# Output projection of a decoder step: the samples' columns of its operands split on chip, and the operand loads in another order

**Profile.** The page is one execution under the profiler, slowest core; times in us unless marked ns, Lnnn a source line. Parts: engine busy times, 40 slices in busy tenths (PEclk is TensorE's granted clock), DMA queues, the critical chain, the costliest instruction groups (busy, mean ns, idle before and its releaser), DMA issues.

```text
span 1855.0 us, 26573 instructions
## 1 busy us (share of the span) xinstructions
PE 1745.8 (94%) x10546; PEld 1619.8 (87%) x10546; DVE 966.2 (52%) x1574; ACT 570.5 (31%) x856; POOL 236.4 (13%) x236
## 2 busy tenths in 40 slices
PE   5999989998999999999999999899988799999996
PEld 4899989987999999999999999766655699999996
DVE  6511167667876665657565656564565321111465
ACT  6311245551122210121111111276674212212443
POOL 5300000013000001214151610020003000000021
PEclk8999999999999999999999999999999899999998
DMA  7142333213322223232332322443457632122485
GB/s 245 35 123 78 80 81 91 70 54 89 87 74 78 70 69 111 69 132 69 113 99 70 121 92 93 112 112 86 115 171 246 249 95 69 57 64 61 142 254 189
DMA packets 252785, 200.07 MB, mean 108 GB/s; under 512 B 25425, under 2 KB 233929, under 8 KB 249992
## 3 DMA queue, kind: packets, MB, share of 16 engines
q1 hardware_dynamic: 236785, 146.12, 28.1%
q10 hardware_dynamic: 10590, 38.79, 5.5%
q0 software_dynamic: 5312, 13.83, 2.4%
HBM read 156.24 MB, written 42.90 MB: 107 GB/s over the span
## 4 chain that ended last, share of the span: by engine, by line
PE 80%; DVE 5%; ACT 4%; issue 4%; DMA 3%; SPq 2%; POOLq 0%; POOL 0%; ACTq 0%; DVEq 0%
PE ps L375 49%; PE ps L1926 18%; PE ps L1840 4%; PE ps L1695 3%; PE ps L1826 2%; ACT pts L1096 1%; PE ps L1860 1%; PE ps L1775 1%; DMA qraw<-proj_scratch 1%; PE ps L1980 1%; DVE wlo L345 1%; DVE alo L1249 1%; DMA orow<-mix_scratch 1%; DVE xt L1269 1%; DVE score L1357 1%
## 5 line engine op out<-in xcount | busy, mean ns | idle before, releaser
L345 DVE TENSOR_TENSOR wlo<-wraw,whi 128x1024 fp32r<-128x1024 f32 x152 | 194.9, 1283 | 632.7 <-ACT whi L336 632.4
L375 PE MATMUL ps<-ahi,whi 128*128 128x344 f32 (+3 forms) x1984 | 441.5, 326 | 5.7 <-ACT stage L576 2.9
L375 PE MATMUL ps<-ahi,wlo 128*128 128x344 f32 (+3 forms) x1984 | 438.7, 324 | 0.0
L375 PE MATMUL ps<-alo,whi 128*128 128x344 f32 (+3 forms) x1984 | 437.6, 324 | 0.0
L375 PEld LDWEIGHTS ps<-ahi,whi 128*128 128x128 f32 x1984 | 339.0, 189 | 12.0 <-ACT stage L576 4.4
L375 PEld LDWEIGHTS ps<-alo,whi 128*128 128x128 f32 x1984 | 339.5, 189 | 0.0
L375 PEld LDWEIGHTS ps<-ahi,wlo 128*128 128x128 f32 x1984 | 339.3, 189 | 0.0
L1926 PE MATMUL ps<-oparts,whi 128*128 128x376 f32 (+1 forms) x1536 | 322.3, 324 | 8.9 <-DVE oparts L1499 8.9
L336 ACT ACTIVATE whi<-wraw 128x1024 fp32r<-128x1024 f32 x152 | 160.9, 1059 | 473.1 <-PE ps L375 316.7
L1926 PEld LDWEIGHTS ps<-oparts,whi 128*128 128x128 f32 x1536 | 261.0, 189 | 10.7 <-DVE oparts L1499 6.7
L1926 PE MATMUL ps<-oparts,wlo 128*128 128x376 f32 (+1 forms) x768 | 204.7, 321 | 0.0
(11 more groups left out here) (222 smaller groups left out, 1626.7 us busy)
## 6 DMA issues: line engine op xcount, KB each, us to landing
wraw<-w_in SPq DMA_DIRECT2D x88, 512.0 KB, 3.8
wraw<-w_out SPq DMA_DIRECT2D x64, 512.0 KB, 4.7
proj_scratch<-stage ACTq DMA_DIRECT2D x36, 524.0 KB, 2.7
orow<-mix_scratch SPq DMA_DIRECT2D x16, 524.0 KB, 5.9
xt<-x_prompt SPq DMA_DIRECT2D x7, 1024.0 KB, 5.9
qraw<-proj_scratch SPq DMA_DIRECT2D x24, 256.0 KB, 4.5
fh<-x_prompt SPq DMA_DIRECT2D x5, 1024.0 KB, 8.8
y_prompt<-fh ACTq DMA_DIRECT2D x5, 1024.0 KB, 5.1
```

Source lines behind the costliest of these rows:

```text
L345: nc.vector.tensor_tensor(lo[:, s, :, 0:width], wraw[:, 2 * p + s, :, 0:width], hi[:, s, :, 0:width].bitcast(F32), ALU.subtract).then_inc( ...
L375: last = nc.tensor.matmul(ps[0:width, 3 * pair(n) + c, 0:tn], w[:, s, k, 0:width], m[:, a, t0:t0 + tn], start=(a == 0 and w is hi and m is ...
```

**Old kernel.**

| what | before |
|---|---|
| time, median of 3 | 1860.92 us |
| profiled execution, its own time | 1856.96 us |
| its span | 1855.0 us |
| TensorE busy | 1745.8 us (94%) |
| VectorE busy | 966.2 us (52%) |
| ScalarE busy | 570.5 us (31%) |
| GpSimd busy | 236.4 us (13%) |
| DMA, mean over the span | 108 GB/s |
| share of the chain that ended last: TensorE, VectorE, ScalarE, DMA | 80%, 5%, 4%, 3% |

**Computes.**

```python
u, z_pool, q, k, v, z_attn, qi, ki, wi = split(rmsnorm(h, norm_g) @ w_in)
o_pool = pool_branch(u, z_pool)               # windowed means, a linear map, a scale, * silu(z_pool): 1024 channels
o_attn = top-256 attention over the keys that the indexer (qi, ki, wi) picks, with ALiBi
         # prompt rows: the prompt's keys; sample rows: cache_k, cache_v through page_table, and the new key
h = h + concatenate([o_pool, o_attn * silu(z_attn)]) @ w_out      # 2048 channels in, 2048 out
y = rmsnorm(h, final_norm_g)                  # prompt rows without the meta rows, and the sample rows
```

**Patch.** The operands are loaded in another order. For operands 8 to 15 only the 1040 prompt columns pass through the scratch; the samples' eight columns are split from osamp by one instruction on ScalarE and one on VectorE, and are awaited before unit 16, which uses them. The loads of operands no longer wait for the samples' result. x for row tiles 3 to 5 is loaded behind the operands and no longer between them. The second halves of the values of samples 3, 6 and 7 are fetched by GpSimd's queue as soon as the narrow attention units begin. TensorE takes operands 3 to 6 of the order ahead of the transposes of the samples' result, and the rest behind them; units after the first take the operands in natural order.

```diff
--- before.py
+++ after.py
@@ -267,7 +267,7 @@
                      "kvtok_kept0", "kvtok_kept1", "kv_out", "kv_turned", "gated", "o_stored0", "o_stored1",
                      "pv_mm", "vnew_in", "sv_used", "so_copied", "so_turned", "ck_in0", "ck_in1", "cv_in0", "cv_in1", "cv0_in4",
                      "cv0_in5", "cv0_in6", "cv0_in7", "cv1_in4", "cv1_in5", "cv1_in6", "cv1_in7",
-                     "sgated", "os_stored", "o_in0", "o_in1", "o_in2", "o_in3", "o_hi", "o_lo",
+                     "sgated", "os_hi", "os_lo", "o_in0", "o_in1", "o_in2", "o_in3", "o_hi", "o_lo",
                      "xb_in0", "xb_in1", "h_added", "h_turned", "squared", "fx_in",
                      "fg_in", "hg_made", "f_scale", "f_act", "f_rms", "f_sqrt", "f_done", "y_out0", "y_out1",
                      "ak_hi", "ak_lo", "knew_kept", "aqk", "aq_hi", "aq_lo", "p_turned", "pt_copied", "amax", "aexp",
@@ -612,7 +612,11 @@
         sptnew = osb[0:1, 0, 0, :]
         WIDE = sum(KVH for i in ATILES if i > NARROW)
         EARLY_VALUES = (3, 6, 7)
-        OPERAND_ORDER = [2, 3, 0, 1] + list(range(4, KT))
+        OPERAND_ORDER = [2, 3, 0, 1, 4, 5, 6, 11, 12, 7, 8, 9, 13, 14, 15, 10]
+
+        def width_of(k):
+
+            return T if k < POOLW // 128 else L
 
         def sample_out(b):
             at = 32 * (b % 4)
@@ -772,7 +776,11 @@
             def load_operand(n):
 
                 k = OPERAND_ORDER[n]
-                sp.dma_start(orow[:, 3 - n % 4, :], mixt[128 * k:128 * k + 128, :]).then_inc(S[f"o_in{n % 4}"], 16)
+                if n == OPERAND_ORDER.index(11):
+                    for p in range(2):
+                        sp.wait_ge(S[f"o_stored{p}"], 16 * len(AUNITS[p::2]))
+                w = width_of(k)
+                sp.dma_start(orow[:, 3 - n % 4, 0:w], mixt[128 * k:128 * k + 128, 0:w]).then_inc(S[f"o_in{n % 4}"], 16)
 
             load_q(0)
             load_q(1)
@@ -837,20 +845,12 @@
                 for r0, n, src in x_parts(t):
                     sp.dma_start(fh6[r0:r0 + n, t, :], src).then_inc(S["fx_in"], 16)
 
-            for k in range(6, KT):
-                if k == POOLW // 128:
-                    with nc.allow_non_contiguous_dma(reason="32-byte rows"):
-                        sp.wait_ge(S["sgated"], 1)
-                        sp.dma_start(mixt[POOLW:D, L:T].rearrange("(h p) t -> p h t", p=128), osamp[:, :, :]
-                                     ).then_inc(S["os_stored"], 16)
-                    sp.wait_ge(S["os_stored"], 16)
-                    for p in range(2):
-                        sp.wait_ge(S[f"o_stored{p}"], 16 * len(AUNITS[p::2]))
-                sp.wait_ge(S["o_lo"], k - 3)
-                load_operand(k)
-                if k in (11, 13, 15):
-                    load_early_x(3 + (k - 11) // 2)
-
+            for n in range(6, KT):
+                sp.wait_ge(S["o_lo"], n - 3)
+                load_operand(n)
+            sp.wait_ge(S["os_lo"], 1)
+            for t in range(3, 6):
+                load_early_x(t)
             sp.wait_ge(S["o_lo"], KT)
             for t in range(3):
                 load_early_x(t)
@@ -1118,7 +1118,9 @@
             def operand_hi(n):
 
                 act.wait_ge(S[f"o_in{n % 4}"], 16 * (n // 4 + 1))
-                nc.scalar.activation(ohi[:, OPERAND_ORDER[n], :], orow[:, 3 - n % 4, :], ACT.Copy).then_inc(S["o_hi"], 1)
+                k = OPERAND_ORDER[n]
+                w = width_of(k)
+                nc.scalar.activation(ohi[:, k, 0:w], orow[:, 3 - n % 4, 0:w], ACT.Copy).then_inc(S["o_hi"], 1)
 
 
             for m in range(0, NSAMP * KVH, 2):
@@ -1150,11 +1152,13 @@
                 nc.scalar.activation(sout[:, half, :], ps[:, 5 + half, 0:KVH * HD], ACT.Copy, scale=sfold[:, 2:3]
                                      ).then_inc(S["so_copied"], 1)
                 if half == 0:
-                    for n in (4, 5, 6):
+                    for n in range(4, 8):
                         operand_hi(n)
-
-            act.wait_ge(S["so_turned"], 1)
-            for n in range(7, KT):
+            for n in range(8, 13):
+                operand_hi(n)
+            act.wait_ge(S["sgated"], 1)
+            nc.scalar.activation(ohi[:, POOLW // 128:KT, L:T], osamp[:, :, :], ACT.Copy).then_inc(S["os_hi"], 1)
+            for n in range(13, KT):
                 operand_hi(n)
 
             def out_evacuate(u):
@@ -1496,7 +1500,8 @@
             def operand_lo(n):
                 k = OPERAND_ORDER[n]
                 dve.wait_ge(S["o_hi"], n + 1)
-                nc.vector.tensor_tensor(olo[:, k, :], orow[:, 3 - n % 4, :], ohi[:, k, :].bitcast(F32),
+                w = width_of(k)
+                nc.vector.tensor_tensor(olo[:, k, 0:w], orow[:, 3 - n % 4, 0:w], ohi[:, k, 0:w].bitcast(F32),
                                         ALU.subtract).then_inc(S["o_lo"], 1)
 
             for m in range(1, NSAMP * KVH, 2):
@@ -1519,7 +1524,7 @@
             dve.wait_ge(S["sp_turned"], 1)
             nc.vector.tensor_copy(spt[:, 4:NPAGES, :], ps[:, 4, :].rearrange("p (j r) -> p j r", r=128)
                                   ).then_inc(S["spt_copied1"], 1)
-            for n in range(3, 7):
+            for n in range(3, 10):
                 operand_lo(n)
             dve.wait_ge(S["so_turned"], 1)
             for half in range(2):
@@ -1532,8 +1537,12 @@
                                                    turned[:, :, x0:x0 + 4],
                                                    zsamp[:, heads, mates].rearrange("p h b -> p b h"), ALU.mult)
             last.then_inc(S["sgated"], 1)
-
-            for n in range(7, KT):
+            for n in range(10, 13):
+                operand_lo(n)
+            dve.wait_ge(S["os_hi"], 1)
+            nc.vector.tensor_tensor(olo[:, POOLW // 128:KT, L:T], osamp[:, :, :],
+                                    ohi[:, POOLW // 128:KT, L:T].bitcast(F32), ALU.subtract).then_inc(S["os_lo"], 1)
+            for n in range(13, KT):
                 operand_lo(n)
             chain(nc.vector.memset(fst[:, :, :], 0.0))
 
@@ -1917,7 +1926,7 @@
 
             def multiply(u, n0):
 
-                n, a = B_OUT + u, OPERAND_ORDER[n0]
+                n, a = B_OUT + u, OPERAND_ORDER[n0] if u == 0 else n0
                 s, k = divmod(a, HALF)
                 if u == 0:
                     pe.wait_ge(S["o_lo"], n0 + 1)
@@ -1928,7 +1937,7 @@
                 return last
 
             pe.wait_ge(S["evac"], before(B_OUT) + 1)
-            pe.wait_ge(S["w_lo"], 2 * B_OUT + 1)
+            pe.wait_ge(S["w_lo"], 2 * B_OUT + 2)
             multiply(0, 0)
             multiply(0, 1)
             pe.wait_ge(S["sexp"], 1)
@@ -1957,6 +1966,8 @@
                     last = nc.tensor.matmul(sample_out(j + 4 * half), sptnew[:, 32 * j:32 * j + 32],
                                             (vnew0, vnew1)[half][0:1, 256 * j:256 * j + 256], start=False, stop=True)
                 last.then_inc(S["sv_used"], 1)
+            for n0 in range(3, 7):
+                multiply(0, n0)
             pe.wait_ge(S["so_copied"], 2)
             for half in range(2):
                 for g in range(KVH):
@@ -1981,15 +1992,22 @@
                                                stage[:, parity(n), o:o + c], ident)
                 last.then_inc(S["h_turned"], 1)
 
-            for u in range(UNITS):
+            for n0 in range(7, KT):
+                last = multiply(0, n0)
+                if n0 in (OPERAND_ORDER.index(7), KT - 1):
+                    last.then_inc(S["w_used"], 1)
+
+            for u in range(1, UNITS):
                 n = B_OUT + u
                 pe.wait_ge(S["evac"], before(n) + 1)
+                if u == NOUT:
+                    pe.wait_ge(S["os_lo"], 1)
                 for s in range(2):
                     pe.wait_ge(S["w_lo"], 2 * n + s + 1)
-                    if s and u:
+                    if s:
                         turn_h(u - 1)
-                    for n0 in range(s * HALF if u or s else 3, (s + 1) * HALF):
-                        last = multiply(u, n0)
+                    for a in range(s * HALF, (s + 1) * HALF):
+                        last = multiply(u, a)
                     last.then_inc(S["w_used"], 1)
             turn_h(UNITS - 1)
 
@@ -2075,8 +2093,11 @@
             pool.wait_ge(S["pages_in"], 16)
             for b in range(NSAMP):
                 load_keys(pool, b, 1)
+            pool.wait_ge(S["p_turned"], blocks_to(WIDE))
+            for b in EARLY_VALUES:
+                load_values(pool, b, 1)
             pool.wait_ge(S["p_turned"], blocks_to(len(AUNITS)))
-            for b in (0, 1, 2, 3, 6, 7, 4, 5):
+            for b in (0, 1, 2, 4, 5):
                 load_values(pool, b, 1)
             pool.wait_ge(S["fg_in"], 16)
             for q in range(3):
```

**Effect.** Change in run time: -0.77%.

The changed kernel took 1844.70 us (median of 5 runs, 1841.97 to 1850.13) beside 1860.15 us for the kernel before: 15.45 us less, ratio 0.9923 with an interval of 0.9899 to 0.9947. The span of the profiled execution went from 1855.0 to 1840.4 us, 14.6 us less.

A forecast was written before the change was run, and what follows sets the result against it. The prediction took waiting for data, with DMA limited to 250 to 255 GB/s, as the bound. Earlier pages and operands, less what x and weights give back, start the third block some 12 us earlier: 1849 us, range 1841 to 1857.

The forecast's parts named there:

- The pages: Value fetches on GpSimd's queue: five of eight second halves remain, about 29 us, there before 1433; TensorE's 8.67 us wait goes.
- The trip of the samples' columns: Samples' columns passing through DRAM before the last eight operands: 2.14 us and the load behind it go.
- about 17 us at 250 GB/s: Last eight operands, 4.2 MB from about 1440: last split ends near 1457 instead of 1471, 14 us earlier.
- The step that failed: DMA engines where the change acts: 250 to 255 GB/s taken as their limit.
- the term for what the delayed x and weights give back: Before the third output block: 6 MB of x and 1 MB of weights land near 1480, wanted at about 1476.
- the sum: Forecast start of the third output block: near 1480.5 us where it was near 1492.3.
- the 12 us forecast to carry through: From the third output block to the end TensorE runs without gaps, so some 12 us of gain remain.
- The way to the other side: Delayed x and weights hold up residual sum and third block; 12 us and 3 more lost, 1864 us; slower: chance 0.05.

The follow-up runs named there:

- second trace of the changed kernel: The changed kernel run once more, unaltered, as the reference for the follow-up runs on the same chip: 1843.58 us, 0.9919 of the kernel before.

**Why the prediction was right: the value pages, and what was mis-sized.**

**The main cause.** Most of the gain is the earlier end of the value pages. Before, TensorE idled 8.67 us until the last page that GpSimd's queue fetched was there. The fetch of the second halves of three samples' values, moved ahead and nothing else, took 10.75 us off the kernel before (0.9942, interval 0.9926 to 0.9958), where the whole change took 13.7 us off beside it; all the rest without it took 4.8 us off. By the traces it is 10.1 and 6.8 of the 16.7 us that went between the end of the prompt's attention and the third output block. Behind that block all these kernels take 362.7 to 363.3 us, so what is won there is won at the end.

**The pages.** The prediction said that with 5 of 8 second halves left on GpSimd's queue the pages would be there before TensorE asks, and that the idle 8.67 us would go. So it was: the second four samples begin without a gap, and with the early fetch undone the wait was back at 9.91 us. The earlier fetch cost nothing where it went: the shift between the two traces, 1.5 us, is there before it starts at 1348.6 (the same products start at 1345.88 before and 1347.40 after) and no larger at the end of the attention (1396.02 and 1397.54). The forecast of 29 us for the 20 pages that remain came out at 27.8 (1398.16 to 1425.92), but partly by luck: 6.9 us of that GpSimd's queue waited for TensorE's transposes to free memory that the pages go to, a wait that the forecast did not have.

**The trip of the samples' columns.** To keep the samples' columns out of DRAM was to save 2.14 us and the load behind it, and to let the last eight operands follow close, in about 17 us at 250 GB/s. The last operand was split 58.4 us behind the end of the attention (1397.54 to 1455.92), where the prediction had 61 (1396.02 to 1457). The DMA rate alone did not pace them. Each of the last ten loads on SyncE's queue (SPq) waited for a split to free its row buffer, 16.5 us in all (who waited for whom, us in total, times, longest us):

```profile
SPq L783 <- DVE oparts L1504: 16.5, 10, 5.8
```

Before, the split that the prediction read as the last, ending at 1471.3, was the last but one, and the last ended 1.25 us later. All of the change without the early pages is worth 4.8 us measured; how much of that is the trip was not measured by itself.

**What was mis-sized.** The step that failed took the 250 to 255 GB/s that the DMA engines moved before for "their limit here". It was a mean over busy and empty moments (and the 22 us between the two stretches it was read from moved 240). Shorter stretches of the kernel before (columns: from and to, us; length, us; busy us (instructions) of TensorE, its weight load, VectorE, ScalarE, GpSimd; TensorE clock; DMA share; GB/s):

```profile
1442.00:1449.00 7.00, 6.40 (x80) 3.60 (x73) 0.34 (x4) 0.81 (x2) 0.00 (x0) 0.81 0.00 0
...
1458.00:1472.00 14.00, 8.50 (x37) 7.29 (x36) 7.29 (x7) 6.81 (x7) 0.00 (x0) 0.88 0.91 377
1472.00:1476.00 4.00, 4.00 (x16) 3.98 (x15) 1.87 (x3) 1.23 (x3) 0.00 (x0) 0.58 0.57 154
```

```profile
1455.00:1470.00 15.00, 8.66 (x36) 7.48 (x36) 7.50 (x6) 7.20 (x7) 0.00 (x0) 0.89 1.02 419
```

The DMA engines stood still for 7 us while the samples' result was made, and moved 377 GB/s for 14 us behind it; cut at 1455 and 1470 us it was 419 for 15 us. After the change they moved 298 GB/s over the 42.6 us that took 59.2 before. So the term for what the delayed x and weights give back was too large: a wait of some 4.5 us (1476 to 1480.5) was forecast, 2.34 us were measured, and 1.2 in a second trace of the changed kernel. With the operands 2.6 us earlier than forecast, this makes up the 4.9 us by which the third block came sooner than the sum had it (79.6 us behind the attention's end, 84.5 forecast); the 12 us forecast to carry through became 16.7 in the stretch, and 13.7 and 15.45 in the two comparisons of measured times.

The Trainium skill, "DMA: Bandwidth & Descriptors", section "Specifications", gives a core about 358 GB/s of HBM. Its section "Bandwidth" measured 425 GB/s on a core alone. By either, 250 was no limit. The trace agrees in that, with 377 and 419 GB/s in the stretches above, which are more than the first figure too.

**The clock.** The prediction did not count it. While TensorE waited for the pages the granted clock (a share of full speed) fell, to 0.77 in the mean of the wait, and the first products behind it ran in 0.64 us a pair where the same pair took 0.40 later on:

```profile
1441.78 0.64 PE L1954 MATMUL ps<-slot,head 128*32 128x256 f32 x2 [8.67 <-DMA slot<-cache_v]
...
1444.68 0.40 PE L1954 MATMUL ps<-slot,head 128*32 128x256 f32 x2
```

In 1472 to 1476 us, behind waits for operands, the clock was 0.58. Busy time for the same products of the stretch went from 75.3 to 71.6 us at 1.00 throughout: 3.7 of the 16.7 us. In that second trace of the changed kernel the clock fell to 0.96 behind the first four samples and the busy time was 72.6, 2.6 less than before; with the early pages alone it was 73.9, so part of it came with the page wait and part with the waits for operands. The clock has two levels, 2.4 GHz and 1.2 GHz, and 0.81 or 0.58 is a mixture of them: pairs like the ones above start 0.43 us apart behind the wait and 0.22 later on, a factor of two. The Trainium skill, "TensorE: Matmul & The Clock Gate", part 1, says that the engine's default is the slow level and that activity releases it; the rows agree, with the fall behind the idle 8.67 us.

**The way to the other side.** It needed the delayed x and weights to hold up the third block so long that all was lost. They held it up by 2.34 us in one trace of the changed kernel and by 1.2 in the other. With the weights put ahead of x, in one run, that wait went altogether, and the stretch was 0.7 to 1.1 us shorter, so little was given back.

**What to carry to other kernels.**

When one engine's queue is the last to bring the data, count what that queue still has to issue when the consumer asks, and move what already has memory into an earlier, quieter stretch: the fetches of three of eight samples' second halves moved ahead were worth 10.75 us. Before a mean rate of the DMA engines is taken for a limit, cut the stretch: 250 GB/s over 30 us here was 0 for 7 us and 377 for 14. The waits of TensorE cost their own length and the slower products behind them, here 2.6 to 3.7 us on top of some 13.

**What the runs showed of the hardware.**

The page fetches of GpSimd's queue did not go at one pace. The timeline of GpSimd (start us, us, instruction, [idle before <-releaser]) in the changed kernel:

```profile
1348.60 1.71 POOL L530 DMA_DIRECT2D vslot<-cache_v  x3 [112.03 <-issue]
...
1359.27 0.54 POOL L530 DMA_DIRECT2D vslot<-cache_v  x1 [0.61 <-issue]
...
1419.04 1.13 POOL L530 DMA_DIRECT2D slot<-cache_v  x2 [6.91 <-PE ps L1892]
```

And in the kernel before:

```profile
1396.32 1.71 POOL L530 DMA_DIRECT2D vslot<-cache_v  x3 [158.34 <-issue]
...
1439.13 0.54 POOL L530 DMA_DIRECT2D slot<-cache_v  x1 [0.41 <-issue]
```

Twelve early pages were issued in 11.2 us (1348.60 to 1359.81), 0.93 us each; in the kernel before 32 pages behind the attention took from 1396.32 to 1439.67, 1.35 us each. The DMA engines moved 213 GB/s in all beside the first (1348.6 to 1360 us) and 259 beside the second. What slowed the second was not tried by itself. In the changed kernel the 20 pages behind the attention took 1.39 us each, with the wait of 6.91 us for TensorE's transposes in it, and 1.04 without.

The same instructions arrived at the end of the attention at times that differ by 5.7 us (1392.66 with the weights ahead of x, 1398.35 in the second trace of the changed kernel), where nothing ahead of that point differs between the two kernels. A stretch between two fixed events was steadier: 79.6 and 80.0 us in the two traces of the changed kernel.
